# Other tables for the turns of an expert gather between the steps of two transformer layers

### What is the reference?

```python
def peer_ffn(h, w_q, sub_keys, u_tab, v_tab):
    q = (xt @ w_q).reshape(n, PEER_HEADS, 2, PEER_QHALF)
    s = jnp.einsum('nhpc,hpkc->nhpk', q, sub_keys)
    top_s, top_i = lax.top_k(s, PEER_TOPK)
    ...
    experts = jnp.take_along_axis(cand_i, best_j, axis=-1)     # 8 heads x 16 per token
    gates = jax.nn.softmax(best_s, axis=-1)
    ...
    a = jnp.einsum('tkd,td->tk', u_tab[e_blk], x_blk)
    w = g_blk * jax.nn.gelu(a, approximate=False)
    return jnp.einsum('tk,tkd->td', w, v_tab[e_blk])

for l in range(DEPTH):     # for context (c_ctx) and latent tokens (c) alike
    yp = layer_norm(ALPHA * yp + g1 * token_mix(yp * (1 + sc1) + sh1))
    yp = layer_norm(ALPHA * yp + g2 * peer_ffn(yp * (1 + sc2) + sh2))
```

### What was edited?

The three tables in `PLACES` get other numbers. The program's instructions, their operands and the order of the steps are the same; what differs is ahead of which step each engine takes which turns. The diff, cut to some lines of each table (a line holds the counts of 56 steps, in a few of the old lines of 55; the second one shown for PE is that of steps 224 to 279):

```diff
     "pe": (
...
-        "4 1 0 0 1 0 0 0 0 0 0 0 0 0 0 0 0 4 0 0 1 0 0 0 1 0 0 0 0 0 0 0 0 0 0 0 0 0 0 0 0 0 0 0 0 0 0 0 0 0 0 1 1 0 0 0 "
-        "0 0 0 0 0 0 0 0 7 1 0 0 0 0 0 0 5 3 0 0 0 0 6 0 0 0 0 0 0 0 7 0 0 0 0 0 0 0 0 0 4 0 12 0 0 2 0 2 0 0 0 0 0 0 0 2 "
...
-        "0 0 0 0 0 0 0 0 76 0 0 0 0 57 0 0 0 0 "),
...
+        "2 1 0 0 1 1 0 0 0 0 0 0 0 1 0 0 0 0 1 2 0 0 0 1 1 0 0 0 0 0 0 0 0 0 0 0 0 0 0 0 0 0 0 1 0 0 0 1 0 0 0 0 0 0 0 1 "
+        "1 0 0 0 0 1 1 1 2 0 0 2 2 0 5 1 0 0 0 0 0 0 0 1 2 0 6 0 0 2 1 0 0 0 0 0 0 0 9 0 0 1 0 2 0 0 0 2 4 0 1 1 0 0 0 2 "
...
+        "0 3 1 6 7 0 0 2 6 7 6 97 6 0 0 0 "
     "act": (
...
-        "0 0 0 0 7 0 5 0 26 0 0 3 0 60 0 0 "),
...
+        "0 0 1 3 1 0 10 4 19 32 5 2 2 0 0 0 "
     "dve": (
...
-        "2 2 1 2 1 2 2 2 1 4 0 1 56 1 0 3 1 121 0 0 0 "),
...
+        "2 0 0 6 9 1 1 20 36 1 33 48 7 0 0 0 "
```

More of the change, by code:

```diff
@@ L374 @@
         "0 0 0 0 0 0 0 0 0 0 0 0 0 0 0 0 0 0 0 0 0 0 0 0 0 0 0 0 0 0 0 0 0 0 0 0 0 0 0 0 0 0 0 0 0 0 0 0 0 0 0 0 0 0 0 0 "
[10 rows of a table removed]
[10 rows of a table added]
+    ),
     "act": (
         "0 0 0 0 0 0 0 0 0 0 0 0 0 0 0 0 0 0 0 0 0 0 0 0 0 0 0 0 0 0 0 0 0 0 0 0 0 0 0 0 0 0 0 0 0 0 0 0 0 0 0 0 0 0 0 0 "
[10 rows of a table removed]
[10 rows of a table added]
+    ),
     "dve": (
         "0 0 0 0 0 0 0 0 0 0 0 0 0 0 0 0 0 0 0 0 0 0 0 0 0 0 0 0 0 0 0 0 0 0 0 0 0 0 0 0 0 0 0 0 0 0 0 0 0 0 0 0 0 0 0 0 "
[10 rows of a table removed]
[10 rows of a table added]
+    ),
 }
```

### What did one profiled run look like?

One profiled execution on the slowest core, in us unless ns is written; L12 is line 12 of the kernel. 1 busy time (PEld: TensorE's weight loads), 2 busy tenths in 40 slices (PEclk: granted clock), 3 DMA queues, 4 the chain that ended last, 5 costly groups with the idle time before them and its releaser, 6 DMA issues.

```text
span 2331.6 us, 22694 instructions
## 1 busy us (share of the span) xinstructions
PE 1963.9 (84%) x7014; PEld 1078.5 (46%) x7014; DVE 1611.9 (69%) x3515; ACT 873.0 (37%) x2609; POOL 875.5 (38%) x772
## 2 busy tenths in 40 slices
PE   7989999899889877799887889999887777777776
PEld 5677656564335322345533555666433232323222
DVE  0159988899894554654995778789989854644545
ACT  2344575433333322543333447443333322322222
POOL 0021455323423343343244435434354444343341
PEclk8999999898989999999999999999999999999999
DMA  9989999999999999999999999999999999999996
GB/s 396 420 324 392 403 421 420 420 367 415 415 421 421 422 422 422 421 421 419 419 413 421 421 374 421 421 419 414 384 402 422 421 421 422 422 422 421 422 422 280
DMA packets 138457, 952.57 MB, mean 409 GB/s; under 512 B 15576, under 2 KB 21848, under 8 KB 23904
## 3 DMA queue, kind: packets, MB, share of 16 engines
q0 software_dynamic: 110592, 805.36, 83.5%
q1 hardware_dynamic: 23168, 139.64, 14.6%
q10 hardware_dynamic: 4576, 6.12, 0.8%
HBM read 948.70 MB, written 2.36 MB: 408 GB/s over the span
## 4 chain that ended last, share of the span: by engine, by line
DMA 42%; PE 26%; DVE 23%; issue 4%; ACT 3%; POOL 1%; SPq 0%; DVEq 0%; ACTq 0%; POOLq 0%
DMA uv_rows<-in_peer_uv,experts 40%; PE acc L902 13%; DVE uv_rows L1558 9%; PE pair L943 5%; PE pair L953 3%; DVE dve_sum L1544 1%; POOL uv_rows L798 1%; DMA wtiles<-in_w_mod 1%; DVE arena L1472 1%; DMA wtiles<-in_w_in 1%; ACT diag L1155 1%; DVE picked L1511 1%; DVE top_i L1469 1%; PE pair L851 1%; PE pair L819 1%
## 5 line engine op out<-in xcount | busy, mean ns | idle before, releaser
L902 PE MATMUL acc<-uv_rows,diag 128*128 128x512 f32 x2708 | 1280.5, 620 | 269.1 <-ACT diag L1155 261.3
L798 POOL DMA_INDIRECT uv_rows<-in_peer_uv,experts x768 | 875.3, 1140 | 1425.7 <-PE acc L902 1122.4
L1558 DVE CUSTOM_DVE_ANT_0 uv_rows<-uv_rows,h_tok 128x1024 f32<-128x1024 f32 x768 | 934.3, 1225 | 545.4 <-DMA uv_rows<-in_peer_uv,experts 537.6
L902 PEld LDWEIGHTS acc<-uv_rows,diag 128*128 128x128 f32 x2708 | 510.3, 197 | 981.1 <-issue 533.3
L1142 ACT ACTIVATE gelu<-dots 128x2 f32<-128x2 f32 x384 | 78.3, 204 | 1110.4 <-DVE dots L1558 1109.7
L1155 ACT ACTIVATE diag<-consts,weight 128x128 f32<-128x128 f32 x677 | 232.0, 386 | 6.2 <-PE acc L902 5.6
L943 PE MATMUL pair<-wtiles,hT 128*128 128x256 f32 x880 | 194.7, 382 | 9.5 <-ACT hT L1103 5.5
L1146 ACT ACTIVATE weight<-gelu,gates 128x1 f32<-128x1 f32 x768 | 184.2, 287 | 12.6
L943 PEld LDWEIGHTS pair<-wtiles,hT 128*128 128x128 f32 x880 | 168.0, 191 | 40.7 <-issue 10.7
L953 PE MATMUL pair<-hT,wtiles 128*128 128x256 f32 (+1 forms) x896 | 160.7, 338 | 0.0
L953 PEld LDWEIGHTS pair<-hT,wtiles 128*128 128x128 f32 x896 | 142.9, 195 | 17.5 <-issue 5.3
(11 more groups left out here) (134 smaller groups left out, 1299.2 us busy)
## 6 DMA issues: line engine op xcount, KB each, us to landing
wtiles<-in_w_mod SPq DMA_DIRECT2D x28, 1024.0 KB, 10.5
wtiles<-in_peer_wq SPq DMA_DIRECT2D x28, 1024.0 KB, 10.2
wtiles<-in_w_in SPq DMA_DIRECT2D x21, 1024.0 KB, 9.3
uv_rows<-in_w_mod SPq DMA_DIRECT2D x20, 1024.0 KB, 15.3
uv_rows<-in_peer_uv,experts POOLq DMA_INDIRECT x768, 17.8
wtiles<-in_w_out SPq DMA_DIRECT2D x12, 1024.0 KB, 9.7
uv_rows<-in_w_in SPq DMA_DIRECT2D x7, 1024.0 KB, 28.6
uv_rows<-in_w_out SPq DMA_DIRECT2D x4, 1024.0 KB, 10.9
```

The lines of the kernel that those rows point to most:

```text
L798: pool.indirect_dma_start(out=uv_rows[:, slot, :, :].rearrange("p t d -> p (t d)"), out_offset=None, in_=i["peer_uv"], in_offset=bass.Indi ...
L902: return nc.tensor.matmul(acc[:, half, :], diag[:, summed_before(n)[0] % DIAGS, :], uv_rows[:, n % RING, 1, half * 512:(half + 1) * 512], ...
L1558: nc.vector.tensor_tensor_reduce(out=uv_rows[:, slot, 0, :], in0=uv_rows[:, slot, 0, :], in1=h_tok[:, q % 3, :], scale=1.0, scalar=0.0, op ...
```

### How fast was the old version?

| | |
|---|---|
| time, median of 3 runs | 2329.86 us (2328.48 to 2334.38) |
| span of the profiled execution | 2331.6 us |
| PE busy | 1963.9 us, 84% |
| VectorE busy | 1611.9 us, 69% |
| ScalarE busy | 873.0 us, 37% |
| GpSimd busy | 875.5 us, 38% |
| bytes moved by DMA | 952.57 MB, mean 409 GB/s |
| the gather's queue | 805.36 MB, 83.5% of the 16 engines' span |
| chain that ended last | DMA 42%, PE 26%, VectorE 23%, issue 4%, ScalarE 3% |

### What did the forecast say?

The prediction took the data path, at 421 GB/s, to bound the kernel. Half of about 32 us of dips was to come back: 2330 - 16 = 2314 us, range 2288 to 2350 us.

### Did it help?

Run time went up by 0.52%.

The changed kernel takes 2342.01 us (median of 8 runs, 2334.32 to 2351.63), the kernel before 2329.41 us beside it (8 runs, 2325.22 to 2335.19). The ratio is 1.0052, 95% interval 1.0034 to 1.0071: slower by about 12 us. The profiled execution took 2351.63 us (span 2349.8 us), the slowest of its eight, so its lags are larger than the median's: the two spans are 18 us apart.

What follows compares the result with a forecast made beforehand.

Steps and rivals of the forecast that it cites:

- What bounds the kernel: Whole kernel once the gather runs: the data path bounds it at 421 GB/s; time changes only where the path lacks work.
- PE's line for steps 224 to 279 has 22 steps with a turn where it had 11: PE's table: smaller, more frequent turns for nearly the same number of rows, returning ring slots sooner.
- the prediction's example of a dip: 466 to 525 us: PE busy throughout, gather at 368 GB/s, GpSimd waiting 49.9 us for PE's sum, once 24.8 us.
- Half of the 32 us back: Dips apart from start, first-routing wait and tail: they add up to about 32 us, half expected back, 16 us.
- The turns follow the mix at almost the same place as before, so the long full stretches should stay full: Ends of the tables' lines: turns stand almost where they stood, so stretches at the full rate should lose nothing.
- The way to the other side that the prediction named: Inside the mix: turns before rows land stop engines, ScalarE adds table loads; about 2367 us; slower had chance 0.31.
- 37 us for five poor slices: Slower case: five more slices as poor as the one at 367 GB/s, 7.5 us each, nothing recovered, about 2367 us.

### Why was the prediction wrong?

**The main cause.** The change made the kernel slower by 12 us (ratio 1.0052), most of it because at three places the new tables set an engine's turns behind a step in which that engine waits for another. From 707 us on ScalarE waits 17.1 us in an exponential of the routing for VectorE, and from 948 us on 10.9 us in the square root of a layer norm, while rows whose dots are done lie behind it; near 720 us GpSimd's longest wait, of 16.7 us, ends with two rows whose turns on PE stand behind modulation steps; near 380 us PE and VectorE hold rows behind the last attention steps (read from the tables and the trace, not tried by itself). The ring has ten slots. With none free, GpSimd issues no load, and the rate falls from 420 or 421 GB/s to 378, 381 and 389 in three windows of 65 us, which start at 340, 690 and 945 us. Moving only six groups of ScalarE's ahead of its waits took the ratio to the kernel before from 1.0063 to 1.0025 on one chip; moving 17 turns of three engines, and leaving everything else new, took it to 1.0001 on another. The prediction's range, 2288 to 2350 us, holds the 2342 us measured, but only because it was wide: the way was wrong.

**What bounds the kernel: right.** The prediction said that the path of the transfers bounds the kernel and that time is won or lost only where it runs short. In the profiled execution the same bytes are reached later after each of three dips and not between them. The Trainium skill, in "HBM Reference", Specifications, gives about 425 GB/s for a core that streams alone; the 421 to 422 GB/s of the full slices here agree.

**"PE's line for steps 224 to 279 has 22 steps with a turn where it had 11", hence smaller and more frequent turns: the step that failed.** Of those 22, 16 are steps of the routing, in which PE has no work. A turn ahead of such a step runs together with the turns up to the next step that PE does work in. Counted at those steps, the line has 12 places for the turns where it had 11. In the profiled execution after, the stretch from 466 to 525 us, which was the prediction's example of a dip, moved 373 GB/s against 368, and GpSimd's waits for PE there fell only from 49.9 to 42.9 us, the longest from 24.8 to 16.5 us.

**"Half of the 32 us back": mis-sized.** Half of what all the dips of before fall short of 421 GB/s was to come back, 16 us. Something did come back at the dip from 466 us on, but little. The window from 466 to 535 us of the kernel before:

```profile
466.00:535.00 69.00, 69.00 (x270) 47.75 (x269) 64.58 (x208) 25.03 (x65) 21.27 (x20) 1.00 0.93 376
```

The same window with the new tables and the 17 turns moved:

```profile
466.00:535.00 69.00, 69.00 (x263) 46.96 (x262) 65.98 (x212) 25.95 (x66) 23.73 (x21) 1.00 0.99 388
```

From 376 to 388 GB/s in 69 us is 2.0 us; the changed kernel itself had 374 GB/s there in one execution and 385 in another. PE is busy for the whole window in both, with the query projections: no order of the turns makes that work shorter. The other dips of before stayed nearly as they were in sum: their slices fell 24.5 us short of 421 GB/s before, 22.7 us after.

**"The turns follow the mix at almost the same place as before, so the long full stretches should stay full": wrong, and here the time was lost.** The prediction put the loss in the full stretches at nothing, from sums at the ends of lines. All three new dips lie in stretches that were full, and fall 17.7 us short there in the profiled execution, 10.3 us in a second one. Sums at the ends of PE's lines (they agree within nine turns up to step 503, and are 111 apart at step 559) say nothing of what matters there, which is where the three tables stand against each other at one step. Taken from the landing of a row to the issue of the load into its slot ten rows later, averaged over 16 rows, a slot was held in the three places for:

| rows of the gather | before, us | after, us | ScalarE's groups moved, us | 17 turns moved, us |
|---|---|---|---|---|
| 64 to 79 | 11.9 | 18.7 | 15.7 | 13.8 |
| 160 to 175 | 9.5 | 17.9 | 15.3 | 11.5 |
| 256 to 271 | 7.8 | 22.8 | 17.4 | 18.1 |

In a full stretch late in the run (rows 672 to 687 before) a load takes 18.0 us to land and the slot is held for 6.7 us more, together ten times the 2.47 us that one row takes. In the three dips loads land in as little as 5.9, 5.8 and 7.0 us, so most of the 18.0 us is taken here for queueing behind other loads: that is the slack from which a hold is paid, and in the dips it is used up. The mean over 16 rows is not a sharp measure, though: at 18.1 us the last place still moved 420 GB/s.

**The way to the other side that the prediction named: half right.** It feared rows awaited before they have landed, and more table loads on ScalarE, and set 37 us for five poor slices. Engines stopped inside the mix did make new poor stretches, three of them. But the loss was not rows awaited too early alone. VectorE's dots stand ahead of its step and wait for landings (in the layer norm near 950 us, four dots in a row that each waited over 1 us for its row), and ScalarE's groups of rows that are ready stand behind the wait for that step. More table loads were not part of it: those before the gelu fell from 71 to 63, all of them from 147 to 132. The Trainium skill, in "ScalarE: Activation LUTs", What ACT_TABLE_LOAD costs, gives 1283 ns for a load and 1380 ns of drain; the trace has the 1283 ns, and no such gap beside it (the instruction before the load at 725.33 us ended at 725.32, the load at 726.61, and the gelu began at 726.63).

**What stays open.** The new tables after step 342 cost 3.3 us when put in alone (ratio 1.0014, 1.0002 to 1.0025). In that trace the lag behind the kernel before grows from 1.7 us at 417 MB to 6.5 at 774 MB, in small steps. In a second execution of the changed kernel it grows there from 6.4 to 11.4 us (in the first from 19.9 to 21.0), so not all of the loss lies in the three dips. One of the small steps comes back in all five traces with the new tables in that part: between 740 and 760 MB (1808 to 1855 us before) they lose 1.6 to 2.5 us, while the two others with the old tables there lose 0.1 us at most. From 1815 to 1890 us GpSimd's longest wait for PE is 11.1 us after and 5.5 before, PE's for ScalarE's diagonals 8.4 and 3.1, and ScalarE's for VectorE's dots 13.3 and 5.4; no turn was moved there to try it. The kernel with 17 turns moved keeps this cost (its lag grows by 2.1 us from 417 to 774 MB). Against it stands a gain at the end: from 950 MB to the end of the span the five traces take 22.5 to 23.1 us, the kernel before and the two with the old tables there 24.3 to 25.4. So the ratio of 1.0001, with an interval from 0.9988 to 1.0014, is a balance, and does not say that nothing is lost any more. Nor was the dip near 380 us tried by itself: a second execution of the changed kernel had 406 GB/s there, the kernel with the turns moved 410, so what moving them is worth at that place is not shown.

### What carries over to other kernels?

In a static order on several in-order engines, write down for every step how far each engine has been allowed to go, and look at the steps where one engine waits for another: work that is ready must stand ahead of the wait, on the engine that waits. Count a turn only at steps in which the engine works; elsewhere it moves nothing. Where a full transfer path is fed through a ring, hold times count more than busy times: the same instructions, at shares of 84% for PE and 36 or 37% for ScalarE in both kernels, differed by 12 us.

### What did the runs show of the hardware?

PE's granted clock was lower in the dips (0.87, 0.82 and 0.84 of 2.4 GHz on the mean of the three windows, against 0.95, 0.95 and 0.97 before; so part of the time it ran at the lower level of 1.2 GHz). It does not make the dips: with the 17 turns moved the second window still had 0.87, and with ScalarE's groups moved 0.84, at 415 and 412 GB/s; with ScalarE's groups moved the first window had 0.95, as before the change, and yet only 401 GB/s.

The stretch of the first routing is a source of spread, whatever the tables behind it. The kernel with the new tables in the first 341 steps and the changed kernel run the same program up to there, yet the slice from 117 to 175 us moved 365 GB/s in one and 325 and 309 in two executions of the other; against the full 421 GB/s, 365 and 309 are 7.8 us apart.
